# A two-part network on one core: the first mixer's inversion and state loop in one block each, the prologue in one block, the low-rank norms in one block

### Which function is being tuned?

```python
def unit_lower_inverse(l_strict):            # chunks of 64
    neg = -l_strict
    inv, power, p = eye + neg, neg, 2
    while p < n:
        power = power @ power
        inv = inv @ (eye + power)
        p *= 2
    return inv

def step(state, inp):                        # gated_delta_rule, 4 chunks of 64, 4 heads
    v_new = uc - einsum('bhck,bhkv->bhcv', wc, state)
    out = einsum('bhck,bhkv->bhcv', qd, state) + einsum('bhcm,bhmv->bhcv', qkc, v_new)
    state = state * exp(gl) + einsum('bhck,bhcv->bhkv', kd, v_new)
    return state, out

def first_block(...):
    cond = silu(c)
    for layer in range(2):
        mod = cond @ mod_w[layer] + mod_b[layer]          # 1024 x 6144 weights
        sh1, sc1, g1, sh2, sc2, g2 = split(mod, 6)
        h = rmsnorm(x, norm_mix[layer]) * (1 + sc1) + sh1
        y = hybrid_mixer(h, ...) if layer == 0 else mla_mixer(h, ...)
        x = x + g1 * y
        x = x + g2 * peer_ffn(modulated norm of x, ...)

# hybrid_mixer: o_a = rmsnorm(gated_delta_rule(...), o_norm) * silu(z); o_b = rope attention; [o_a, o_b] @ w_out
# mla_mixer: rmsnorm(cq, q_norm) @ w_uq and rmsnorm(ckv, kv_norm) @ w_ukv, then attention
```

### What was edited?

The inversion's five rounds become one block with signals between the engines; each half of the eight matrices has its own signal, and a round hosts eight products instead of sixteen. The carried-state loop becomes one block with two state buffers, the update ahead of the outputs, and eight products a chunk as before. The gated norm counts squares per token with one column (`head_norms`) in place of `scaled_root`. The key scaling hosts 16 products instead of 12, the attention 16, and the rest is done in `end_aside` ahead of the output projection. The prologue's first loads, products, rope tables, masks and norm stand in one block, and the norm is applied before the modulation is known; most small loads are issued by SyncE. The two low-rank norms of the latent attention share one block, with the sixteen products placed after them.

```diff
# helpers
+    def keep_row(self, act, j):
+        name, g, c0, n_c = self.jobs[j]
+        act.wait_ge(self.unit_used.sem, self.aside_unit + 4 * (j + 1))
+        if self.stored0 + j:
+            act.wait_ge(self.row_stored.sem, self.stored0 + 16 * n_c * j)
+        self.nc.scalar.activation(self.row, self.ps[:, self.aside_banks[j % len(self.aside_banks)], :], ACT.Copy
+                                  ).then_inc(self.row_moved.sem, 1)
+    def store_row(self, sp, j):
+        name, g, c0, n_c = self.jobs[j]
+        sp.wait_ge(self.row_moved.sem, self.moved0 + j + 1)
+        for c in range(n_c):
+            sp.dma_start(self.dram[f"rows_{name}"][g // 4, :, c, g % 4 * 4:g % 4 * 4 + 4, :].rearrange("q m p -> q (m p)"),
+                         self.row[c:P:32, :]).then_inc(self.row_stored.sem, 16)
+    def fetch_group(self, sp, j):
+        for u in range(self.aside_unit + 4 * j, self.aside_unit + 4 * (j + 1)):
+            self.fetch(sp, u + RING)
+    def groups_hosted(self, first, n):
+        kept = [j for j in range(first, first + n - 1)]
+        self.row_moved.up(n - 1), self.row_stored.up(sum(16 * self.jobs[j][3] for j in kept))
+        self.n_used += 4 * n
+        self.products_at += 8 * n
+        self.to_keep = [first + n - 1]
...
# attention(..., hosted=0)
             def _(pe):
                 for h in range(heads + 2):
+                    if hosted and 1 <= h <= heads:
+                        self.aside_products(pe, hosted0 + (h - 1) * hosted // heads, hosted0 + h * hosted // heads)
...
+            if hosted:
+                self.aside_counted(block, hosted0, hosted0 + hosted)
+                self.keep_rows(block)
...
# hybrid: inversion
-        span = 2
...
-            span *= 2
+        rounds = CHUNK.bit_length() - 2
+        half = PR // 2
+        part = lambda x, i: x[:, i * half:(i + 1) * half, :]
+        bank = lambda b: ps[:, b, :].rearrange("p (c m) -> p c m", m=P)
+        made, kept, turned, terms, added = (self.powers_made, self.powers_kept, self.turned_kept, self.inverse_made,
+                                            self.inverse_added)
+        group0 = self.products_at // 8
+        assert self.products_at % 8 == 0
+        def half_times(lhsT, rhs, b, i):
+            for p in range(i * half, (i + 1) * half):
+                ins = nc.tensor.matmul(ps[:, b, p % half * P:(p % half + 1) * P], lhsT[:, p, :], rhs[:, p, :],
+                                       start=True, stop=True)
+            return ins
+        with self.block() as block:
+            @block.tensor
+            def _(pe):
+                for n in range(rounds):
+                    for i in range(2):
+                        if n:
+                            pe.wait_ge(turned.sem, turned.n + 2 * (n - 1) + i + 1)
+                        half_times(pwT, pw, i, i)
+                        half_times(pw, pwT, 2 + i, i).then_inc(made.sem, 1)
+                    self.aside_products(pe, 8 * (group0 + n), 8 * (group0 + n) + 4)
+                    for i in range(2):
+                        pe.wait_ge(kept.sem, kept.n + 2 * n + i + 1)
+                        if n:
+                            pe.wait_ge(added.sem, added.n + 2 * (n - 1) + i + 1)
+                        half_times(pw, invT, 4 + i, i).then_inc(terms.sem, 1)
+                    self.aside_products(pe, 8 * (group0 + n) + 4, 8 * (group0 + n) + 8)
+            @block.vector
+            def _(dve):
+                for n in range(rounds):
+                    for i in range(2):
+                        dve.wait_ge(made.sem, made.n + 2 * n + i + 1)
+                        v.tensor_copy(part(pw, i), bank(i)).then_inc(kept.sem, 1)
+                    for i in range(2):
+                        dve.wait_ge(terms.sem, terms.n + 2 * n + i + 1)
+                        v.tensor_tensor(part(invT, i), part(invT, i), bank(4 + i), ALU.add).then_inc(added.sem, 1)
+            @block.scalar
+            def _(act):
+                for n in range(rounds):
+                    for i in range(2):
+                        act.wait_ge(made.sem, made.n + 2 * n + i + 1)
+                        s.activation(part(pwT, i), bank(2 + i), ACT.Copy).then_inc(turned.sem, 1)
+                    if n:
+                        self.keep_row(act, group0 + n - 1)
+            @block.sync
+            def _(sp):
+                for n in range(rounds):
+                    self.fetch_group(sp, group0 + n)
+                    if n:
+                        self.store_row(sp, group0 + n - 1)
+        for x in (made, kept, turned, terms, added):
+            x.up(2 * rounds)
+        self.groups_hosted(group0, rounds)
...
-            self.aside(block, 12)
+            self.aside(block, 16)
...
# hybrid: carried state
-        state = A.take(HEADS, P)
+        states = [A.take(HEADS, P) for _ in range(2)]
         vnew = vbeta
         hv = lambda x: x.rearrange("p (h t) c -> p h t c", t=TT)
         oview = two(4)
-        for n in range(T // CHUNK):
...
-                    def _(pe):
+        chunks = T // CHUNK
+        place = lambda n: (n // nch, slice(n % nch * CHUNK, (n % nch + 1) * CHUNK))
+        carried, valued, updated, stated = self.carried, self.values_made, self.updates_made, self.states_made
+        group0 = self.products_at // 8
+        assert self.products_at % 8 == 0
+        with self.block() as block:
+            @block.tensor
+            def _(pe):
+                for n in range(chunks):
+                    t, r = place(n)
+                    old = states[n % 2]
+                    if n:
+                        pe.wait_ge(stated.sem, stated.n + n)
                         for h in range(HEADS):
-                            nc.tensor.matmul(ps[:, 0, h * P:(h + 1) * P], wT[:, h * TT + t, :], state[:, h, :],
...
-                def _(pe):
+                            ins = nc.tensor.matmul(ps[:, 0, h * P:(h + 1) * P], wT[:, h * TT + t, :], old[:, h, :],
+                                                   start=True, stop=True)
+                        ins.then_inc(carried.sem, 1)
+                    self.aside_products(pe, 8 * (group0 + n), 8 * (group0 + n) + 4)
+                    pe.wait_ge(valued.sem, valued.n + n + 1)
+                    if n < chunks - 1:
+                        for h in range(HEADS):
+                            p = h * TT + t
+                            ins = nc.tensor.matmul(ps[:, 2, h * P:(h + 1) * P], kdec[r, p, :], vnew[r, p, :],
+                                                   start=True, stop=True)
+                        ins.then_inc(updated.sem, 1)
                     for h in range(HEADS):
                         p = h * TT + t
                         if n:
-                            nc.tensor.matmul(oview[:, p, r], state[:, h, :], qT[:, p, r], start=True, stop=False)
+                            nc.tensor.matmul(oview[:, p, r], old[:, h, :], qT[:, p, r], start=True, stop=False)
                         nc.tensor.matmul(oview[:, p, r], vnew[r, p, :], qk[r, p, r], start=(n == 0), stop=True)
-                    for h in range(HEADS):
...
-                        upd = ps[:, 2, h * P:(h + 1) * P]
+                    self.aside_products(pe, 8 * (group0 + n) + 4, 8 * (group0 + n) + 8)
+            @block.vector
+            def _(dve):
+                for n in range(chunks):
+                    t, r = place(n)
+                    if n:
+                        dve.wait_ge(carried.sem, carried.n + n)
+                        v.tensor_tensor(hv(vnew)[r, :, t, :], hv(u)[r, :, t, :],
+                                        ps[r, 0, :].rearrange("p (h c) -> p h c", h=HEADS), ALU.subtract
+                                        ).then_inc(valued.sem, 1)
+                    else:
+                        v.tensor_copy(hv(vnew)[r, :, t, :], hv(u)[r, :, t, :]).then_inc(valued.sem, 1)
+                    if n < chunks - 1:
+                        dve.wait_ge(updated.sem, updated.n + n + 1)
                         if n:
-                            v.scalar_tensor_tensor(state[:, h, :], state[:, h, :],
-                                                   rowexp[:, h * TT + t, r.stop - 1:r.stop], upd, ALU.mult, ALU.add)
-                        else:
-                            v.tensor_copy(state[:, h, :], upd)
-                self.aside(block, 8)
+                            dve.wait_ge(stated.sem, stated.n + n)
+                        for h in range(HEADS):
+                            upd = ps[:, 2, h * P:(h + 1) * P]
+                            if n:
+                                ins = v.scalar_tensor_tensor(states[(n + 1) % 2][:, h, :], states[n % 2][:, h, :],
+                                                             rowexp[:, h * TT + t, r.stop - 1:r.stop], upd, ALU.mult, ALU.add)
+                            else:
+                                ins = v.tensor_copy(states[(n + 1) % 2][:, h, :], upd)
+                        ins.then_inc(stated.sem, 1)
+            @block.scalar
```

(187 more changed lines are left out.)

72 lines of the change are left out of this document (13 added, 59 removed).

### What did one profiled run look like?

The page is one execution under the profiler, slowest core; times in us unless marked ns, Lnnn a source line. Parts: engine busy times, 40 slices in busy tenths (PEclk is TensorE's granted clock), DMA queues, the critical chain, the costliest instruction groups (busy, mean ns, idle before and its releaser), DMA issues. The chain is left out here.

```text
span 3815.9 us, 54799 instructions
## 1 busy us (share of the span) xinstructions
PE 3382.4 (89%) x20488; PEld 2890.5 (76%) x20488; DVE 2146.6 (56%) x4063; ACT 1445.7 (38%) x2229; POOL 41.6 (1%) x66
## 2 busy tenths in 40 slices
PE   5976999999999778999999999799876999976897
PEld 4843899998888566999997887577545787754797
DVE  3512379875888612599776887434754433233453
ACT  3311344444555322444444554332323332232343
POOL 0000000000000000000000000000110000000000
PEclk8996999999999887999999999899987999978898
DMA  5474466656888542566657887223551333220353
GB/s 164 145 270 145 131 204 196 179 176 185 242 242 242 167 133 61 175 212 182 178 177 225 242 242 218 79 72 117 206 167 51 88 93 93 84 66 6 106 168 123
DMA packets 225069, 596.63 MB, mean 156 GB/s; under 512 B 27425, under 2 KB 97441, under 8 KB 224577
## 3 DMA queue, kind: packets, MB, share of 16 engines
q1 hardware_dynamic: 219504, 588.03, 50.4%
q10 hardware_dynamic: 5328, 5.43, 0.4%
HBM read 558.16 MB, written 35.19 MB: 155 GB/s over the span
## 5 line engine op out<-in xcount | busy, mean ns | idle before, releaser
L2024 PE MATMUL ps<-h_split,split_layer 128*128 128x256 f32 x6144 | 775.1, 286 | 10.2 <-DVE split_layer L1813 10.2
L2024 PEld LDWEIGHTS ps<-h_split,split_layer 128*128 128x128 f32 x6144 | 748.9, 192 | 13.1 <-DVE split_layer L1813 13.1
L2170 PE MATMUL ps<-split_layer,h_split 128*128 128x512 f32 x3072 | 701.2, 391 | 13.8 <-DVE h_split L2154 13.8
L2170 PEld LDWEIGHTS ps<-split_layer,h_split 128*128 128x128 f32 x3072 | 579.7, 189 | 134.9 <-DVE split_layer L2137 14.1
L587 PE MATMUL ps<-h_parts_ffn,split_ffn 128*128 128x512 f32 (+1 forms) x2112 | 382.4, 342 | 14.9 <-DVE split_ffn L555 8.6
L587 PEld LDWEIGHTS ps<-h_parts_ffn,split_ffn 128*128 128x128 f32 x2112 | 331.5, 193 | 66.3 <-issue 17.0
L1813 DVE TENSOR_TENSOR split_layer<-ring,split_layer 128x1024 fp32r<-128x1024 f32 x256 | 312.4, 1222 | 80.5 <-ACT split_layer L1952 78.9
L2137 DVE TENSOR_TENSOR split_layer<-ring,split_layer 128x1024 fp32r<-128x1024 f32 x256 | 313.7, 1225 | 0.1
L555 DVE TENSOR_TENSOR split_ffn<-ring,split_ffn 128x1024 fp32r<-128x1024 f32 x132 | 160.4, 1225 | 255.1 <-ACT split_ffn L541 247.2
L1960 ACT ACTIVATE kept_layer<-ps 128x256 f32<-128x256 f32 x256 | 98.6, 385 | 459.6 <-PE ps L2024 459.6
L2119 ACT ACTIVATE split_layer<-ring 128x1024 fp32r<-128x1024 f32 x256 | 267.9, 1046 | 4.6 <-PEq L312 4.6
(11 more groups left out here) (556 smaller groups left out, 3889.9 us busy)
## 6 DMA issues: line engine op xcount, KB each, us to landing
ring<-in_experts SPq DMA_DIRECT2D x512, 512.0 KB, 3.9
ring<-in_mod SPq DMA_DIRECT2D x96, 512.0 KB, 4.9
ring<-in_ada SPq DMA_DIRECT2D x96, 512.0 KB, 4.5
ring<-in_ffn_in SPq DMA_DIRECT2D x88, 512.0 KB, 3.6
hidden_layer<-kept_layer SPq DMA_DIRECT2D x256, 128.0 KB, 2.0
x_sb<-hidden_layer SPq DMA_DIRECT2D x256, 128.0 KB, 3.9
ring<-in_ffn_out SPq DMA_DIRECT2D x44, 512.0 KB, 3.7
ring<-in_peer_q SPq DMA_DIRECT2D x32, 512.0 KB, 3.6
```

The lines of the kernel that those rows point to most:

```text
L2024: ins = nc.tensor.matmul(ps[:, 4 + j % 2, 0:T], w[:, part, c], self.hsplit[:, moving, k, :], start=(k == 0 and n == 0), stop=(k == KT - 1 ...
L2170: ins = nc.tensor.matmul(ps[:, 2 * t + h, :], wsplit(j, a)[:, t * P:(t + 1) * P], w[:, b, h * 512:(h + 1) * 512], start=(j == 0 and n == 0 ...
```

### What were the times without the change?

| | |
|---|---|
| time, median of 3 runs | 3819.09 us (3815.25 to 3819.92) |
| the profiled execution's own time, and its span | 3817.63 us, 3815.9 us |
| mean granted TensorE clock | 0.932 |
| TensorE, VectorE, ScalarE busy | 3382.4, 2146.6, 1445.7 us |
| prologue, to the first projection of the mixer | 0 to 61.8 us |
| input projections of the mixer | 61.8 to 177 us |
| inversion, five rounds | 182.2 to 257.9 us |
| key scaling and the products with the inverse | 257.9 to 279.8 us |
| carried-state loop, four chunks | 280.0 to 336.8 us |
| copy, norm and gate | 337.8 to 358.2 us |
| rope and attention | 359.9 to 389.8 us |
| output projection | 391.7 to 423 us |
| low-rank norms of the latent attention | 1355.7 to 1375.8 us |

### What did the forecast say?

Two stages of the first mixer, the inversion and the carried-state loop, were taken to bound the change; 33 + 18 + 9 + 8 + 2 - 2.5 - 3 - 14 = 50.5 us saved gave 3769 us, range 3748 to 3794 us.

### Faster or slower?

The edit hardly moved the run time (-0.43%).

The changed kernel took 3801.66 us (median of 13 runs), the kernel before 3818.21 us over its 13. The ratio is 0.9957, 95% interval 0.9946 to 0.9969: 16.5 us off (12 to 21), where 50.5 were forecast. The profiled execution has a span of 3804.7 us, 11 us less than the one of before.

What follows compares the result with a forecast made beforehand.

Steps and rivals of the forecast that it cites:

- inversion: First mixer's inversion: a round of 15.16 us falls to about 8.4 us with half the products; five rounds save 33 us.
- carried-state loop: First mixer's loop over chunks: period of 15.3 us falls to about 10 us; four chunks save about 18 us.
- norm: Gated norm: its two reciprocals of 3.35 us become tiny, so its stretch of 18 us loses 9.
- prologue: Before the first projection at 61.84 us: Silu waits less, norm and tables lie under products, two handovers go; 8 us off.
- latent norms: Latent attention's norms (20.1 us): products start behind the norms, four of eight pieces must still arrive; 2 us off.
- key scaling: Beside the key scaling: four extra modulation products cost 2.5 us.
- products in the attention: In the attention: sixteen modulation products taken out of the inversion cost 3 us.
- products ahead of the output projection: Last sixteen products alone: four pieces ready, four arriving at 1.9 us each, then a row store; 14 us in all.
- way to a slower kernel: Long expert stages: a fuller TensorE gets less clock, 1.5% of 3382 us busy time, 51 us, giving 3820 us.

### Why the forecast missed

The kernel took 3801.66 us where 3769 (3748 to 3794) were forecast: the direction and the largest gains were right, and two thirds of the sum were not there at the end. Term by term, in one trace against one (us, gains positive):

| term | forecast | in the traces |
|---|---|---|
| inversion | 33 | 34.7 |
| carried-state loop | 18 | 20.7 |
| norm | 9 | -1.5 |
| prologue | 8 | 8.9 |
| latent norms | 2 | -8.3 |
| key scaling | -2.5 | -8.3 |
| products in the attention | -3 | -8.9 |
| products ahead of the output projection | -14 | -20.3 |
| sum | 50.5 | 17.0 |

Of the 39 us that were short, 18 are products and rows in the three places that took them over, and 21 are the two norm stages; three terms came out 5 us better.

**The main cause, and the one that the experiments show, is that the products taken out of the inversion cost as much where they were put.** Two norm stages that lost time instead of winning it are the other half of what is missing. The forecast let the inversion win 33 us by halving its products, and charged 17 us for 32 of them in the attention and ahead of the output projection. The inversion went from 75.7 to 41.0 us, 34.7 won. The stretch from the first scores to the output projection went from 19.2 to 48.4 us, 29.2 lost. With these 32 products left out altogether it was 18.8 us, and the kernel took 3777.8 us. With all sixteen products a round kept in the merged inversion the inversion took 73.6 us, that stretch 18.9, and the kernel 3800.2 us, the same time as the changed one within an error of some 8 us: halving them was worth nothing that can be measured. Merging the inversion's blocks by itself takes off at most a few microseconds (2.1 in the trace), because its rounds wait for pieces of weights (eight in 13.8 us).

**The step that failed** first is the price of the moved products: "3 us" for sixteen in the attention and "14 us" for sixteen in the tail, the stretch between the attention and the output projection. The first is less than the forecast's own rows give for sixteen products on TensorE (two times 1.93 us, 3.9 in all). The attention's block grew by 8.9 us: 4.5 because the products stand in a chain of short steps, where the next step waits behind them, and 4.4 because a row is stored and the next one moved before it ends. The tail grew by 20.3 us. Its products took 13.3 us from the first to the last, and then came two stores in a row, 7.7 us, where the forecast had one. The first row was ready at 348.8 us and stored at 358.2, behind fetches on SyncE that wait for pieces to be used. With rows stored ahead of those fetches the first scores to the output projection took 45.3 us, 2 to 3 us less than the same code otherwise (47.3 and 48.4). The Trainium skill, page "DMA: Bandwidth & Descriptors", section "Anatomy of one DMA", says of DMAs on GpSimd's path that any wait for a semaphore is done by the issuing sequencer before the dispatch, and that the fixed cost, about 2 us, is mostly the wait for the write's receipt, longest to HBM. SyncE's stores here agree on the first. From a store's issue to ScalarE's release it took 2.3 us in the attention's block (338.92 to 341.18), but 4.3 us in the tail, directly behind fetches (358.21 to 362.51), and there the measured number decides. Four more products went beside the rope, which the forecast left out; they cost nothing (12.7 us from the rope to the first scores before, 12.5 after).

**Key scaling, 2.5 us off forecast.** From the first transposes behind the inversion to the loop's block it was 22.1 us and is 30.4, 8.3 lost. Four more products in the scaling are 2.8 us of that, as forecast; 3.6 us are row stores left over from the merged inversion, which the transposes' blocks wait for and which the forecast put at nothing, and 1.9 us lie between the products with the inverse and the loop.

**Carried-state loop, 18 us forecast.** From its block's start to the copy of its result it was 58.3 us and is 37.7, 20.7 won. The forecast's 10 us a chunk was at the low clock, from 15.3; the merged loop ran its later chunks at full clock (granted clock 1.00 from 258 to 274.5 us, 0.50 from 251 to 255.5), 7.1 us each. So the size is near the forecast, but part of it is clock that the forecast did not count, and 5.3 us off each of four chunks would have been 21 and not 18. This part lasts: with the merged loop alone in the kernel before, 13 us (7 to 19) were won in time, 21 us in the trace at the start of the expert stage.

**Norm, 9 us forecast.** From the copy of the result to the rope it was 21.6 us and is 23.1. This is the second step that failed: the forecast priced the reciprocals, which went from 3.35 us each to 0.20, and not what stands behind them. From the squares to the last scaling 2.8 us were won (13.1 to 10.3), as TensorE has a longer part now (3.57 us of counting by columns besides 3.78 us of widening). The hosted products wait for that part, the next pieces are fetched only when these are used, and 7.9 us were lost behind the norm. The 3.5 us won ahead of it are not the norm's: with the merged loop ahead of the old norm they were won too, and from the squares to the rope the old norm took 16.1 us there and the new one takes 21.0. The new norm cost 4.9 us in the traces; no run put it back alone, so its part in the kernel's time is not shown.

**Prologue, 8 us forecast.** 8.9 us in the trace (the first projection starts at 51.6 to 53.1 us in the six traces with the new prologue, at 60.4 and 61.8 in the two with the old), and with the new prologue alone in the kernel before 8 us (3 to 13) were won in time. The size is right; which of its three reasons (Silu's place, the norm and tables under the products, two handovers) gave how much, no run parts.

**Latent norms, 2 us off forecast.** The stretch went from 21.2 to 29.5 us, 8.3 lost (27.6 and 27.7 us in two more traces of the same code). All sixteen products stand behind both norms, so that the first starts 8 us in, four pieces must still come, and the two rows are stored one after the other. The forecast had seen the pieces, but not that the late start outweighs what the merged norms win, nor the rows. With rows stored ahead of the fetches the stretch was 23.3 us, and with the old norms put back 20.3. In the kernel's time this could not be seen (3801.1 us), so the loss is shown for the stretch and not for the whole.

**The rest.** At the start of the expert stage the changed kernel is 27.3 us ahead (423.66 to 396.32); behind the latent norms 17.2 are left (1375.80 to 1358.62). The measured 16.5 us (12 to 21) agrees with that. In the single traces the unchanged code behind the latent norms took 6 to 20 us longer than in the trace of before, and longest with the new prologue alone, where the mixer was the old one; it looks like a spread between executions. (The Trainium skill, page "TensorE: Matmul & The Clock Gate", section "Part 1", says that one kernel meets a different number of slow matmuls from run to run; the granted clocks of 0.925 to 0.934 in these traces agree.) The forecast's way to a slower kernel, a lower clock in the expert stages, was not seen: the granted clock was 0.99 in both traces in the first layer's expert stage (432 to 1290 us before, 405 to 1265 after), and 0.96 in both from 1420 to 2400 us.

The two parts that moved at most four products, the loop (13 us) and the prologue (8 us), are by themselves as large as the whole gain.

### What carries over to other kernels?

Work that is moved out of a stage in order to shorten it must be priced where it goes, with the start of its transfers and the stores behind it; in a chain of short steps or at a block's end it can cost as much as in the stage that it left. Price a shorter step by what stands behind it, too: the new norm was shorter by itself and its stage was longer. Where one queue both fetches ahead and stores results, put the store of a finished result ahead of fetches that wait for later work (here 2 to 6 us off a stage in the traces, not shown in the kernel's time). When several blocks are merged, change the place of the hosted work in a kernel of its own, since its cost can hide a gain of the same size.

### What was not expected of the hardware?

- Merging the loop's blocks gave back clock as well as waits: a pair of its 128x64 product instructions took 0.69 us before and 0.43 in the merged loop, at a granted clock of 0.50 (1.2 GHz, 296 to 299 us) and 1.00 (2.4 GHz, 258 to 274.5 us). The tail, behind 5.16 us of idle time, was at the half clock (granted clock 0.50 from 344.5 to 348 us): sixteen product instructions took 3.64 us there, 1.92 us in the busy stages.
- The same row's store took 2.3 us from its issue to ScalarE's release in the attention's block, and 4.3 us directly behind fetches of 512 KB pieces.
- The same code, from the latent norms to the end, took 2429 to 2449 us in eight profiled executions, a spread as large as the gain. A difference of 9 us in one stage of a trace could not be found again in the medians of 5 and 13 runs.
